# In the wide projection GpSimd makes the low part of each weight piece's second half, and VectorE makes five convolution taps behind each half

## The chip, the cores and the metric

One Trainium2 chip, one of its NeuronCores. The metric is the device time of one execution in microseconds; the time of a kernel is the median of its runs.

## What is computed

Two transformer-like blocks run one after the other on 256 tokens of width 1024 in float32. The first block puts 16 meta tokens in front, and has a feed-forward (width 2816), a mixer with two kinds of attention, and a second feed-forward. The second block starts with a modulated norm and a wide projection, from which a gated linear recurrence and a causal depthwise convolution are fed. Then it looks up rows of two tables of 16384 experts. The part around the change is this (shapes: `u` 256x1024, `w_in` 1024x8192, `conv_w` 31x1024):

```python
u = rms_norm_2(h, norm1_g[l]) * (1 + sc1) + sh1
z = u @ w_in[l]
zq, zf, zi, zg, zca, zcb, zga, zgb = jnp.split(z, IN_SPLITS_2, axis=-1)
f = lb + (1.0 - lb) * jax.nn.sigmoid(zf.astype(jnp.float32))
o = hgrn2_chunkwise(heads(zq), heads(1.0 - f), heads(zi), heads(jnp.log(f)))
...
glu = zca * jax.nn.sigmoid(zcb)
cv = causal_depthwise_conv(glu, conv_w[l], conv_b[l])     # 31 taps on each of 1024 channels
cv = jax.nn.silu(layer_norm(cv, conv_ln_g[l], conv_ln_b[l]))
y_b = cv @ w_b[l]
```

## The kernel before

All weights come as a stream of pieces of 1 MB, each a tile of 128 partitions x 2048 columns, through a ring of four slots in SBUF. SP's queue loads piece p once the semaphore `used` stands at p - 3. It is the counter that whoever finishes last with a piece raises. Behind each load SP's queue also copies blocks of the two expert tables into one table of pairs (`pair_up`: two copies of 512 KB within DRAM), one block a piece in the wide projection and two a piece in the gate pieces. The gathers at the end wait for all of them.

**Split products.** Most products are made in three passes. A weight half (128x1024) is split into a high part, which ScalarE makes by a copy to fp32r (`high`, line 826), and a low part, the half less its high part. TensorE multiplies high by high, high by the activations' low part and low by high (lines 2094 to 2096), 24 matmuls for a half. There are buffers for four halves, so ScalarE's high part of half n waits until TensorE has finished half n - 4 (`half_used`). TensorE waits with `parts_ready` for `lo_done` at the first half of a piece and for `used` at the second, which is raised by the low part of that second half. In the feed-forwards VectorE makes the low part of the first half (`low`, line 1291) and GpSimd that of the second (line 739).

**The wide projection.** It is 16 pieces `z` and 4 pieces `zi`. The first two pieces are computed from tokens that are not normalised yet; GpSimd makes the low part of their second halves. For the 18 other pieces VectorE makes both low parts, with `z_low(n)` (line 1571): n even is the first half, n odd the second. The first two of these stand between the steps of the norm (`norm(3, ...)`, lines 1328 to 1339), the others in a loop over n from 2 to 35. From n = 3 on each turn of the loop also takes three or four convolution taps (`conv(3 + n % 2)`, line 1619: one multiply-add over 128x256 with two operands in SBUF and a weight per partition). There are 240 taps over four pairs of channel tiles, behind two first taps for each pair (line 1614). At four turns `unit_made` makes the product of two projected parts that the convolution reads (line 1605). ScalarE evicts each finished half of the projection (line 1048) and makes a high part behind it.

**Gate pieces and levels.** TensorE's order here is written out by hand. It runs 12 gate pieces in plain float32 (line 2487) between the eight levels of the recurrence (`level`, line 2502), then sums over the channels for the layer norm (lines 2531 and 2537) behind levels 4 and 5. VectorE's order is a level's operands (`level_in`, lines 1649 to 1660), the mask of the level before (`level_out`, line 1672) and taps: 24 behind level 0, 26 behind each of levels 1 to 3, and the rest (22) behind level 4. GpSimd fills `suf` (line 774) and makes one product (line 777) between its last low part of the projection and this stage.

Of the kernel before, what the change touches and what calls it, by code (L numbers as in the profile page):

```python
# [24 lines left out]
ALU = mybir.AluOpType  # L25
# [24 lines left out]
RING = 4  # L50
BLOCKS = 16
PIECE = BLOCKS * P
HALF = PIECE // 2
# [37 lines left out]
FFN_P = FT + FT * KT // BLOCKS  # L91
PARTS = [("ffn1", FFN_P), ("w_in", 8), ("w_out", 4), ("ffn2", FFN_P), ("z", 16), ("zi", 4), ("z_gate", 12),
         ("w_b", 4), ("w_a", 4), ("w_out_2", 4), ("wq", 8)]
BASE = {}
# [68 lines left out]
def runs(base, n, peel=0):  # L163

    at, out = base, []
    while at < base + n:
        left = base + n - at
        if at % RING == 0 and left >= 2 * RING and at - base >= peel:
            out.append((at, left // RING))
            at += left // RING * RING  # L170
        else:
            out.append((at, 0))
            at += 1
    return out


def each_piece(eng, base, n, body, peel=0):

    for at, turns in runs(base, n, peel):
        if not turns:  # L180
            body(at, at % RING, at // RING)
            continue
        with eng.Fori(0, turns) as i:
            for slot in range(RING):
                body(i * RING + (at + slot), slot, i + at // RING)


def program(nc, a, out):
    ctx = ExitStack()
    with ctx:  # L190
        def sb(name, shape, dt=F32):
            return ctx.enter_context(nc.sbuf_tensor(name, shape, dt))

        def sem(name):
            return ctx.enter_context(nc.semaphore(name))
# [9 lines left out]
        ada = sb("ada", [P, 48])  # L205
        lb = sb("lb", [P, 6, KT])
        gain1 = sb("gain1", [P, KT])
# [7 lines left out]
        ring = sb("ring", [P, RING, PIECE])  # L215
# [13 lines left out]
        def view(*shape):  # L229
            n = int(np.prod(shape))  # L230
            assert spot[0] + n <= ARENA, (spot[0], n)
            v = arena[:, spot[0]:spot[0] + n]
            spot[0] += n
            names = "abcd"[:len(shape)]
            if len(shape) == 1:
                return v
            return v.rearrange(f"p ({' '.join(names)}) -> p {' '.join(names)}",
                               **dict(zip(names, shape)))

        def parts(name, *shape):  # L240

            t = nc.alloc_sbuf_tensor_at(name, [P] + list(shape), F32R, offset=arena_at + 4 * spot[0])
            view(*shape)
            return t[:, :, :], t[:, :, :].bitcast(F32)
# [5 lines left out]
        def V(name, k=0, n=1):  # L250
            return cols[:, COL[name] + k:COL[name] + k + n]
# [11 lines left out]
        w_hi, w_hi_f = parts("w_hi", 4, HALF)  # L263
        w_lo, _ = parts("w_lo", 4, HALF)
# [53 lines left out]
        z = view(4, KT, SEQ)  # L318
# [80 lines left out]
        used = sem("weights_used")  # L399
# [30 lines left out]
        hi_done = sem("hi_done")  # L430
        lo_done = sem("lo_done")
# [129 lines left out]
        def half_number(part, piece, e):  # L561

            return (piece - GAPS[part]) * 2 + e

        def w_parts(part):

            return (late_hi, late_lo, late_hi_f) if part == 2 else (w_hi, w_lo, w_hi_f)
# [156 lines left out]
        def _(pool):  # L724
# [5 lines left out]
            def low(k, piece, slot, e):  # L730

                half = slot % 2 * 2 + e
                pool.wait_ge(hi_done, half_number(k, piece, e + 1))
                if e:
                    pool.wait_ge(lo_done, piece + (1 - GAPS[k]))
                    if isinstance(piece, int) and piece == BASE["w_b"]:
                        pool.wait_ge(used, piece)
                _, lo, hi = w_parts(k)
                pool.tensor_tensor(lo[:, half, :], ring[:, slot, e * HALF:(e + 1) * HALF], hi[:, half, :], ALU.subtract  # L739
                                   ).then_inc(used if e else lo_done, 1)  # L740
# [22 lines left out]
            piece = BASE["ffn2"]  # L763
            half = piece % 2 * 2 + 1
# [3 lines left out]
            pool.wait_ge(used, piece)  # L768
            pool.wait_ge(first_low, 1)
            pool.sem_inc(used, 1)  # L770
            each_piece(pool, piece + 1, FFN_P + 1, lambda piece, slot, turn: low(1, piece, slot, 1))

            pool.wait_ge(half_used, half_number(1, BASE["z"] + RAW, 0))
            pool.memset(suf[:, :, :], 1.0).then_inc(suf_set, 1)
# [502 lines left out]
        def _(dve):  # L1277
# [9 lines left out]
            def low(k, piece, slot):  # L1287

                half = slot % 2 * 2
                dve.wait_ge(hi_done, half_number(k, piece, 1))  # L1290
                dve.tensor_tensor(w_lo[:, half, :], ring[:, slot, 0:HALF], w_hi_f[:, half, :], ALU.subtract).then_inc(lo_done, 1)  # L1291
# [28 lines left out]
            def norm(n, gain, shift=None, between=()):  # L1320

                c = NORM_COLS[n]
                w = c.stop - c.start

                def u_low(k):
                    dve.wait_ge(u_hi_done, KT * n + k + 1)
                    if shift is None:
                        dve.tensor_tensor(u_lo[:, k, 0:w], u[:, k, 0:w], u_hi_f[:, k, 0:w], ALU.subtract).then_inc(u_lo_done, 1)
                    else:
                        dve.scalar_tensor_tensor(u_lo[:, k, 0:w], u[:, k, 0:w], shift(k), u_hi_f[:, k, 0:w], ALU.add, ALU.subtract  # L1330
                                                 ).then_inc(u_lo_done, 1)

                dve.wait_ge(sqrt_done, n + 1)
                dve.reciprocal(rstd[:, 0:w], rstd[:, 0:w]).then_inc(rstd_done, 1)
                if n == 1:
                    low(0, BASE["w_in"] + 2, (BASE["w_in"] + 2) % RING)
                dve.wait_ge(rstd_done, n + 1)
                for k in range(KT):
                    dve.scalar_tensor_tensor(u[:, k, 0:w], h[:, k, c], gain(k), rstd[:, 0:w], ALU.mult, ALU.mult
                                             ).then_inc(u_done if shift is None else u_scaled, 1)  # L1340
                    if k >= 2:
                        u_low(k - 2)
                    for at, part in between:
                        if at == k:
                            part()
                for k in range(KT - 2, KT):
                    u_low(k)
# [212 lines left out]
            then(dve.scalar_tensor_tensor(gain1[:, :], ada[:, 8:16], 1.0, V("norm1", 0, KT), ALU.add, ALU.mult), ada_done)  # L1560
            ffn(1, lambda k: gain1[:, k:k + 1])

            def z_low(n):

                piece, e = BASE["z"] + 2 + n // 2, n % 2
                slot = piece % RING
                half = slot % 2 * 2 + e
                dve.wait_ge(hi_done, half_number(1, piece, e + 1))
                if n == 1:
                    dve.wait_ge(used, piece)  # L1570
                dve.tensor_tensor(w_lo[:, half, :], ring[:, slot, e * HALF:(e + 1) * HALF], w_hi_f[:, half, :], ALU.subtract
                                  ).then_inc(used if e else lo_done, 1)

            norm(3, lambda k: gain1[:, k:k + 1], lambda k: ada[:, k:k + 1], between=[(1, lambda: z_low(0)), (4, lambda: z_low(1))])

            dve.wait_ge(ada_mm, 2)
            for n in range(2 * RAW):
# [23 lines left out]
            def unit_made(pair):  # L1601

                both = slice(2 * pair, 2 * pair + 2)
                dve.wait_ge(z_ev, 4 * (pair + 1))
                dve.tensor_tensor(pad_glu[:, both, PAD:PAD + SEQ], z[:, 0, both], z[:, 1, both], ALU.mult).then_inc(pad_done, 1)

            def conv(n):

                for at in range(tap[0], min(tap[0] + n, KT // 2 * TAPS)):
                    pair, step = divmod(at, TAPS)  # L1610
                    if step == 0:
                        dve.wait_ge(pad_done, pair + 1)
                        for m in range(2 * pair, 2 * pair + 2):
                            dve.tensor_scalar(cv[:, m, :], pad_glu[:, m, 0:SEQ], V("conv_w", m), V("conv_b", m), ALU.mult, ALU.add
                                              ).then_inc(conv_step, 1)
                    j, e = step // 2 + 1, step % 2
                    m = 2 * pair + e
                    dve.wait_ge(conv_step, pair * (2 * CONV_K) + 2 * (j - 1) + e + 1)
                    dve.scalar_tensor_tensor(cv[:, m, :], pad_glu[:, m, j:j + SEQ], V("conv_w", j * KT + m), cv[:, m, :],  # L1619
                                             ALU.mult, ALU.add).then_inc(conv_step, 1)  # L1620
                tap[0] += n

            for n in range(2 * (BASE["z_gate"] - BASE["z"] - 2)):
                if n >= 2:
                    z_low(n)
                if n % 4 == 3 and n // 4 < KT // 2:
                    unit_made(n // 4)
                if n >= 3:
                    conv(3 + n % 2)

            def blocks(x, b, e):

# [173 lines left out]
            def without(chains, rests):  # L1806

                for (v, _, src), rest in zip(chains, rests):
                    step(dve.match_replace(rest, v[:, 0:8], src, -3.0e38))
# [1046 lines left out]
```

## Time and profile before

| | before |
|---|---|
| median of 3 runs | 1588.83 us (1588.33 to 1591.2) |
| profiled execution, span from first to last instruction | 1588.5 us |
| TensorE busy | 1468.6 us, 92% |
| VectorE busy | 1057.5 us, 67% |
| GpSimd busy | 568.3 us, 36% |
| ScalarE busy | 546.7 us, 34% |
| mean granted TensorE clock | 0.976 of full |
| wide projection | about 598 to 720 us |
| gate pieces and levels | about 720 to 847 us |

No time of the profiled execution other than its span was recorded; the span is 0.3 us under the median of the runs. Times inside the profile count from its first instruction. Matmuls overlap in the pipeline and their recorded durations overlap too, so that the pace of TensorE is read from the distance between starts. The same holds, less strongly, for VectorE: a 479 ns tap follows the one before it after 395 ns.

### The profile page before, as it was taken

How to read it: one execution, taken by the hardware profiler on the slowest of the kernel's cores; microseconds unless marked ns; L12 is line 12 of the kernel's file. 1: busy time of each engine (PE TensorE's matmuls, PEld its weight loads, DVE VectorE, ACT ScalarE, POOL GpSimd, SP SyncE). 2: the span in 40 equal slices, each digit the busy share in tenths (PEclk: the TensorE clock that was granted, in tenths of full speed). 3: DMA queues.
4: the chain of work that ended last, by engine and by line, in shares of the span. 5: the costliest groups of instructions: out<-in, count | busy, mean ns of one | idle time of the engine just before them, and what ended most of it. 6: DMA issues, size and time to landing. Idle time of an engine off the chain costs nothing.

```text
span 1588.5 us, 22804 instructions
## 1 busy us (share of the span) xinstructions
PE 1468.6 (92%) x8300; PEld 1127.3 (71%) x8300; DVE 1057.5 (67%) x2176; ACT 546.7 (34%) x1129; POOL 568.3 (36%) x383
## 2 busy tenths in 40 slices
PE   8999999999999999999999999898989897788687
PEld 7999997767999999999989994444444343333233
DVE  6655376776744328998984567785858585858556
ACT  5434353463544436452116242221212121212113
POOL 2455337220344441001001325455545445544442
PEclk9999999999999999999999999999999999989999
DMA  9888958997999997999955959999999999999996
GB/s 361 306 332 316 350 212 346 309 328 250 399 367 371 378 369 285 383 391 341 362 198 212 401 206 366 428 426 427 426 428 426 427 427 427 427 427 427 426 427 282
DMA packets 99814, 571.91 MB, mean 360 GB/s; under 512 B 11536, under 2 KB 11664, under 8 KB 50448
## 3 DMA queue, kind: packets, MB, share of 16 engines
q1 hardware_dynamic: 61056, 298.15, 50.9%
q0 software_dynamic: 37520, 268.47, 40.3%
q10 hardware_dynamic: 1152, 4.16, 0.7%
q8 instruction: 52, 0.85, 0.2%
q14 instruction: 34, 0.28, 0.0%
HBM read 569.67 MB, written 135.27 MB: 444 GB/s over the span
## 4 chain that ended last, share of the span: by engine, by line
PE 54%; DMA 24%; DVE 11%; SPq 5%; POOL 3%; issue 2%; ACT 1%; ACTq 0%; DVEq 0%; POOLq 0%
DMA arena<-pairs,eidx 15%; PE ps L2710 12%; PE ps L2096 8%; PE ps L2094 8%; PE ps L2095 8%; DMA ring<-pairs,eidx 6%; DVE arena L1619 3%; SPq L649 3%; PE ps L2183 2%; PE ps L2181 2%; PE ps L2182 2%; SPq L648 2%; POOL w_lo L739 2%; DMA arena<-in_ada 2%; PE ps L2601 2%
## 5 line engine op out<-in xcount | busy, mean ns | idle before, releaser
L2710 PE MATMUL ps<-arena 128*128 128x512 f32 x912 | 431.7, 627 | 82.3 <-ACT arena L1238 82.3
L2710 PEld LDWEIGHTS ps<-arena 128*128 128x128 f32 x912 | 178.0, 200 | 320.9 <-issue 205.5
L1948 DVE CUSTOM_DVE_ANT_0 arena<-arena 128x1024 f32<-128x1024 f32 x228 | 275.7, 1224 | 157.4 <-DMA arena<-pairs,eidx 157.3
L806 POOL DMA_INDIRECT arena<-pairs,eidx x227 | 269.1, 1185 | 288.5 <-PE ps L2710 244.8
L739 POOL TENSOR_TENSOR w_lo<-ring,w_hi 128x1024 fp32r<-128x1024 f32 x76 | 207.8, 2736 | 260.1 <-DVE w_lo L1291 176.1
L2094 PE MATMUL ps<-u_hi,w_hi 128*128 128x256 f32 (+1 forms) x912 | 259.5, 285 | 3.4 <-POOL w_lo L739 2.2
L2096 PE MATMUL ps<-u_hi,w_lo 128*128 128x256 f32 (+1 forms) x912 | 259.5, 285 | 0.0
L2095 PE MATMUL ps<-u_lo,w_hi 128*128 128x256 f32 (+1 forms) x912 | 259.1, 284 | 0.0
L826 ACT ACTIVATE w_hi<-ring 128x1024 fp32r<-128x1024 f32 x188 | 197.8, 1056 | 149.9 <-PE ps L2183 71.2
L2094 PEld LDWEIGHTS ps<-u_hi,w_hi 128*128 128x128 f32 x912 | 172.1, 189 | 5.1 <-issue 3.1
L2096 PEld LDWEIGHTS ps<-u_hi,w_lo 128*128 128x128 f32 x912 | 172.3, 189 | 0.0
L2095 PEld LDWEIGHTS ps<-u_lo,w_hi 128*128 128x128 f32 x912 | 171.5, 188 | 0.0
L1291 DVE TENSOR_TENSOR w_lo<-ring,w_hi 128x1024 fp32r<-128x1024 f32 x71 | 89.5, 1260 | 81.2 <-ACT w_hi L826 81.1
L1232 ACT ACTIVATE arena<-arena 128x4 f32<-128x4 f32 (+1 forms) x73 | 15.0, 206 | 350.4 <-DVE arena L1948 350.4
L1238 ACT ACTIVATE arena<-con,arena 128x128 f32<-128x128 f32 x256 | 82.8, 391 | 124.1 <-DVE arena L1972 116.9
L1619 DVE SCALAR_TENSOR_TENSOR arena<-arena,cols 128x256 f32<-128x256 f32 x240 | 98.3, 478 | 0.0
L2183 PE MATMUL ps<-glu_hi,w_lo 128*128 (+2 forms) x320 | 91.0, 284 | 0.0
L1374 DVE TENSOR_TENSOR arena<-arena,ps 128x272 f32<-128x272 f32 (+1 forms) x44 | 18.9, 429 | 108.3 <-PE ps L2096 105.6
L2181 PE MATMUL ps<-glu_hi,w_hi 128*128 (+2 forms) x320 | 90.8, 284 | 0.0
L2182 PE MATMUL ps<-glu_lo,w_hi 128*128 (+2 forms) x320 | 90.8, 284 | 0.0
L2487 PE MATMUL ps<-u,ring 128*128 128x256 f32 x384 | 86.7, 387 | 0.0
L1357 DVE SCALAR_TENSOR_TENSOR arena<-arena,silu_c 128x1536 f32<-128x1536 f32 x32 | 64.9, 2033 | 27.8 <-DMA arena<-in_ada 27.7
(390 smaller groups left out, 2440.4 us busy)
## 6 DMA issues: line engine op xcount, KB each, us to landing
ring<-in_stream SPq DMA_DIRECT2D x121, 1024.0 KB, 7.1
pairs<-in_peer_u SPq DMA_DIRECT2D x128, 512.0 KB, 7.8
pairs<-in_peer_v SPq DMA_DIRECT2D x128, 512.0 KB, 9.0
arena<-in_ada SPq DMA_DIRECT2D x32, 768.0 KB, 6.6
arena<-in_stream SPq DMA_DIRECT2D x8, 1024.0 KB, 10.2
arena<-pairs,eidx POOLq DMA_INDIRECT x227, 17.3
h<-in_x_t SPq DMA_DIRECT2D x2, 544.0 KB, 5.1
ring<-in_stream SPq DMA_DIRECT2D x2, 512.0 KB, 7.3
```

The source lines that it names most:

```text
L739: pool.tensor_tensor(lo[:, half, :], ring[:, slot, e * HALF:(e + 1) * HALF], hi[:, half, :], ALU.subtract).then_inc(used if e else lo_done, 1)
L806: pool.indirect_dma_start(slot_of(n), None, pairs, own).then_inc(landing(n)[0], 16)
L826: act.activation(w_parts(k)[0][:, half, :], ring[:, slot, e * HALF:(e + 1) * HALF], ACT.Copy).then_inc(hi_done, 1)
L1619: dve.scalar_tensor_tensor(cv[:, m, :], pad_glu[:, m, j:j + SEQ], V("conv_w", j * KT + m), cv[:, m, :], ALU.mult, ALU.add).then_inc(conv_s ...
L1948: dve.tensor_tensor_reduce(row, row, hf[:, n % HEAD_ROWS // TOPK, :], 1.0, 0.0, ALU.mult, ALU.add, dots[:, n % HEAD_ROWS:n % HEAD_ROWS + 1 ...
L2094: pe.matmul(dst, hi[:, half, block], x[0][:, b, 0:w], start=(b == 0), stop=False)
L2095: pe.matmul(dst, hi[:, half, block], x[1][:, b, 0:w], start=False, stop=False)
L2096: mm = pe.matmul(dst, lo[:, half, block], x[0][:, b, 0:w], start=False, stop=(b == KT - 1))
L2181: pe.matmul(ps[:, m, 0:w], w_hi[:, half, block], hi, start=first, stop=False)
L2182: pe.matmul(ps[:, m, 0:w], w_hi[:, half, block], lo, start=False, stop=False)
L2183: mm = pe.matmul(ps[:, m, 0:w], w_lo[:, half, block], hi, start=False, stop=False)
L2710: mm = pe.matmul(ps[:, Y_BANKS[j // TOPK] + half, :], diag[:, n % DIAGS, :], slot_of(n)[:, D + half * 512:D + half * 512 + 512], start=(hd ...
```

## The change

GpSimd's loop of low parts for second halves goes on from the second piece of the projection to the last (`zi` included). `z_low` is gone; VectorE makes the first half's low part with `low`, one in the norm and one in every second turn of the loop, and takes five taps in each turn instead of three or four. The rest of the order is as it was; the calls of `conv` in the level stage ask for the same counts and stop at 240 taps in all.

```diff
@@ block.gpsimd
-            each_piece(pool, piece + 1, FFN_P + 1, lambda piece, slot, turn: low(1, piece, slot, 1))
+            each_piece(pool, piece + 1, BASE["z_gate"] - piece - 1, lambda piece, slot, turn: low(1, piece, slot, 1))
@@ block.vector
-            def z_low(n):
-
-                piece, e = BASE["z"] + 2 + n // 2, n % 2
-                slot = piece % RING
-                half = slot % 2 * 2 + e
-                dve.wait_ge(hi_done, half_number(1, piece, e + 1))
-                if n == 1:
-                    dve.wait_ge(used, piece)
-                dve.tensor_tensor(w_lo[:, half, :], ring[:, slot, e * HALF:(e + 1) * HALF], w_hi_f[:, half, :], ALU.subtract
-                                  ).then_inc(used if e else lo_done, 1)
-
-            norm(3, lambda k: gain1[:, k:k + 1], lambda k: ada[:, k:k + 1], between=[(1, lambda: z_low(0)), (4, lambda: z_low(1))])
+            norm(3, lambda k: gain1[:, k:k + 1], lambda k: ada[:, k:k + 1],
+                 between=[(1, lambda: low(1, BASE["z"] + 2, (BASE["z"] + 2) % RING))])
...
             for n in range(2 * (BASE["z_gate"] - BASE["z"] - 2)):
-                if n >= 2:
-                    z_low(n)
+                if n >= 2 and n % 2 == 0:
+                    piece = BASE["z"] + 2 + n // 2
+                    low(1, piece, piece % RING)
                 if n % 4 == 3 and n // 4 < KT // 2:
                     unit_made(n // 4)
                 if n >= 3:
-                    conv(3 + n % 2)
+                    conv(5)
```

## Rows read from the trace of the kernel before

**Rows 1.** Chain that ended last, level stage: start us, us, what.

```profile
799.51 8.68 DVE arena L1619 x22
```

**Rows 2.** Stretches: length; busy PE, PEld, DVE, ACT, POOL; granted clock; DMA share; GB/s.

```profile
660.00:680.00 20.00, 20.00 (x171) 20.00 (x171) 20.00 (x37) 9.38 (x15) 0.00 (x0) 1.00 1.02 401
722.00:806.00 84.00, 84.00 (x483) 76.51 (x483) 83.48 (x147) 10.27 (x22) 1.37 (x1) 1.00 0.95 350
```

**Rows 3.** Timeline of VectorE in the projection: start us, us, engine, line, operation.

```profile
636.73 0.68 DVE L1605 TENSOR_TENSOR arena<-arena 128x512 f32<-128x512 f32 x1
637.34 1.66 DVE L1619 SCALAR_TENSOR_TENSOR arena<-arena,cols 128x256 f32<-128x256 f32 x4
638.92 1.21 DVE L1571 TENSOR_TENSOR w_lo<-ring,w_hi 128x1024 fp32r<-128x1024 f32 x1
640.06 1.27 DVE L1619 SCALAR_TENSOR_TENSOR arena<-arena,cols 128x256 f32<-128x256 f32 x3
```

**Rows 4.** Timeline of ScalarE: evictions of two successive halves.

```profile
655.88 0.39 ACT L1048 ACTIVATE arena<-ps 128x256 f32<-128x256 f32 x1 [1.51 <-PE ps L2096]
...
658.72 0.38 ACT L1048 ACTIVATE arena<-ps 128x256 f32<-128x256 f32 x1 [1.51 <-PE ps L2096]
```

**Rows 5.** Timeline of VectorE: ahead of the loop, its ends, the next stage.

```profile
617.75 0.16 DVE L1581 COPY z_shift<-ps 128x1 f32<-128x1 f32 x1 [2.05 <-PE ps L2096]
...
622.99 2.36 DVE L1571 TENSOR_TENSOR w_lo<-ring,w_hi 128x1024 fp32r<-128x1024 f32 x2
...
711.84 1.67 DVE L1619 SCALAR_TENSOR_TENSOR arena<-arena,cols 128x256 f32<-128x256 f32 x4
720.83 3.63 DVE L1649 TENSOR_TENSOR arena<-arena 128x1024 f32<-128x1024 f32 x1 [7.32 <-PE ps L2475]
...
728.60 0.73 DVE L1614 TENSOR_SCALAR arena<-arena,cols 128x256 f32<-128x256 f32 x2
```

**Rows 6.** Timeline of TensorE in the level stage.

```profile
720.53 7.07 PE L2487 MATMUL ps<-u,ring 128*128 128x256 f32 x32
...
786.69 14.03 PE L2487 MATMUL ps<-u,ring 128*128 128x256 f32 x64
800.56 3.68 PE L2502 MATMUL ps<-arena 128*128 128x64 f32 x32
804.07 2.81 PE L2531 MATMUL ps<-arena,con 128*128 128x256 f32 x12
...
810.52 4.95 PE L2502 MATMUL ps<-arena 128*128 128x64 f32 x32 [1.53 <-DVE arena L1654]
815.27 9.33 PE L2487 MATMUL ps<-u,ring 128*128 128x256 f32 x32
824.44 3.62 PE L2537 MATMUL ps<-arena,con 128*128 128x256 f32 x16
```

**Rows 7.** Two stretches, and the TensorE wait ahead of the first.

```profile
399.44 0.76 PE L2109 MATMUL ps<-arena,con 128*128 128x256 f32 x2 [2.07 <-DVE w_lo L1291]
...
400.00:408.00 8.00, 8.00 (x45) 7.37 (x44) 4.37 (x6) 3.54 (x7) 3.79 (x2) 0.79 1.01 371
...
812.00:826.00 14.00, 14.00 (x61) 12.35 (x61) 10.42 (x8) 3.64 (x4) 0.00 (x0) 0.76 0.06 9
```

**Rows 8.** VectorE beside GpSimd: timelines; by line, duration ns minimum/median/maximum.

```profile
226.10 3.48 DVE L1339 SCALAR_TENSOR_TENSOR u<-h,cols,rstd 128x272 f32<-128x272 f32 x3
...
226.48 2.38 POOL L739 TENSOR_TENSOR w_lo<-ring,w_hi 128x1024 fp32r<-128x1024 f32 x1 [11.81 <-ACT w_hi L826]
...
L1339 DVE SCALAR_TENSOR_TENSOR u<-h,cols,rstd x8: 488/490/2655, 226.1 to 232.9; 128x272 f32<-128x272 f32 x8
...
L1310 DVE SCALAR_TENSOR_TENSOR raw_lo<-h,cols,raw_hi x5: 474/480/2266, 396.0 to 402.6; 128x256 fp32r<-128x256 f32 x5
...
718.71 4.67 POOL L777 TENSOR_TENSOR arena<-arena 128x2048 f32<-128x2048 f32 x1 [99.11 <-ACT arena L1085]
```

**Rows 9.** Page, DMA issues: KB each, median us from issue to landing.

```profile
ring<-in_stream SPq DMA_DIRECT2D x121, 1024.0 KB, 7.1
```

## The prediction

> **What bounds the kernel now.** I read the chain that ended last first. Between 727 and 810 us it names nothing but VectorE, and almost all of that is convolution taps at line 1619 [rows 1]. Taken alone it says: take 49 taps out of this stretch and win 49 of them. The busy time by stretches says otherwise. From 722 to 806 us TensorE is busy for 84.00 of 84.00 us beside VectorE's 83.48, and in the wide projection, from 660 to 680 us, both are busy for 20.00 of 20.00 [rows 2]. A chain follows one of two engines that are both full. So I took a ledger of each engine, stage by stage.
>
> *Wide projection.* VectorE's order for one half piece is a low part and then three or four taps. A low part occupies it from 638.92 to 640.06, 1.14 us, and four taps from 637.34 to 638.92, 0.395 us each [rows 3]. TensorE's pace shows in ScalarE's evictions, one per half: 658.72 less 655.88 is 2.84 us, 5.7 us a piece [rows 4]. VectorE uses 2x1.14 + 7x0.395 = 5.05 us of that, and 0.6 us more where a product of two units is made. It just keeps up, so TensorE sets the end, 720.5 us. As a test of my way of adding, VectorE's loop from its first low part at 622.99 [rows 5]: 34 low parts x 1.14 = 38.8, 116 taps x 0.395 = 45.8, four products x 0.61 (636.73 to 637.34) = 2.4, three pairs of first taps x 0.73 = 2.2; together 712.2. The trace has 711.84 + 1.67 = 713.5 [rows 5], and the missing 1.3 us are short waits for ScalarE.
>
> *Gate pieces and levels.* TensorE runs from 720.53 to 807 us with no idle time in front of any row, then waits for the last tap among the averages of line 2531, and 1.53 us for VectorE's next level operand [rows 6]. Then its clock falls: 0.76 of full on average over 812 to 826 us [rows 7].
>
> **The change, part by part.** 18 second-half low parts (pieces z+2 to the last of zi) go from VectorE to GpSimd. One lies in the norm, 17 in the loop. Taps in the loop go from 116 to 33x5 = 165. The taps left for the level stage fall from 124 to 75: its calls take 24, 26 and 25, and the two last ones, of 26 and 22 before, take none.
>
> 1. *Bare VectorE time.* A piece now costs 1.14 + 10x0.395 = 5.09 us instead of 5.05. With nothing else TensorE would still pace the stage, and it would end where it does.
>
> 2. *The low part on GpSimd.* It takes 2.38 us there alone [rows 8], against TensorE's 2.84 us a half. It may start once VectorE's first half is made. TensorE then has a half to work on, so 2.4 us and a signal fit nearly within it. I add 0.1 us at the end only.
>
> 3. *What GpSimd does to VectorE.* This decides. In the second norm VectorE issues three operations of line 1339, which read two SBUF operands each, as a tap does. They begin at 226.10 and should take 1.33 us, yet take 3.48. GpSimd's low part starts at 226.48 and takes 2.38. Of the eight operations of that line the median is 490 ns and the longest 2655 [rows 8]: one was held for 2.16 us, until GpSimd had finished, while GpSimd lost nothing. It got in between two queued VectorE operations. Line 1310 shows one held for 2266 - 480 = 1786 ns. At 720.83 a VectorE product takes 3.63 us beside GpSimd's product of 718.71 to 723.38 [rows 5, 8], where a subtraction of the same shape takes 1.21 [rows 3]. Before the change GpSimd makes no low part during the taps. Afterwards each of its low parts follows directly on VectorE's, just where ten taps with two SBUF operands are queued. I take 2.16 us per piece, the nearest row by shape and by order. The ends are 1.79 and 2.38, the whole instruction.
>
> The Trainium skill has this as a rule (SBUF — State Buffer, Who interferes with whom): a VectorE instruction with two SBUF inputs and a GpSimd instruction that reads SBUF exclude one another, and the later one waits for the whole of the other. By that rule the price is up to 2.38, and the sum below would be +24.9 instead of +21.5.
>
> 4. *Sum for the projection.* The last first-half low part is ready at 623.0 + 17x1.14 (19.4) + 155 taps before it x 0.395 (61.2) + 2.4 + 2.2 + 16 holds x 2.16 (34.6) = 742.8 us. Two last halves at 2.8 and the 0.1 give 748.5, against 720.5: +28.0 us. With a hold of b us in general this is 16b - 6.7, where 6.7 is the slack that VectorE would have without holds.
>
> 5. *In the norm.* One low part (1.14) leaves, one hold (2.16) comes: VectorE is 1.0 us later. Ahead of 617.75 it has been idle for 2.05 us for a tile of TensorE's raw-token pieces [rows 5], and TensorE wants the norm's results only behind these. Hidden. Without that cover it would cost 1.0.
>
> 6. *Behind GpSimd's longer queue.* The fill of suf (1.8 us) and the product at line 777 (4.67 us [rows 8]) now stand behind its last low part. That ends near 745.3, so they end near 747.1 and 751.8. TensorE asks for the product only after gate piece 0, at 748.5 + 6.94. VectorE's last ten taps and first level operand are held by it, to about 754. TensorE wants that operand after gate piece 0 and 32 short matmuls, 10.4 us into the stage, at about 759. Hidden; without that cover some 5 us.
>
> 7. *SP's queue.* A piece counts as used when GpSimd's low part is done, about 2.6 us after VectorE's. The load it frees takes 7.1 us at the median [rows 9] and is wanted two pieces later, over 11 us, and pieces come slower than before. The copies of table rows behind each load move with it. Nothing.
>
> 8. *Level stage.* The 49 saved taps are 49x0.395 = 19.4 us of VectorE. But TensorE is contiguous up to the averages of line 2531: 804.07 plus 16 matmuls x 0.217 (13.87/64, from 786.69 to 800.56) is 807.5, and level 5 starts at 810.52 [rows 6]. Only these 3.0 us can close. If they do, the fall of the clock behind them should go too: level 5 takes 815.27 - 810.52 = 4.75 against 3.51 (800.56 to 804.07), and the gate piece takes 9.17 (to 824.44) against 6.94 [rows 6], 3.5 us together. Gain 6.5 us, the other 12.9 us of taps were never on TensorE's path.
>
> Sum: +28.0 - 6.5 = +21.5 us. The profiled span is 1588.5 us and the median of the runs 1588.83, 0.3 us more for what lies around it. Forecast 1610 us. In terms of b the whole change is 16b - 13.2: it breaks even at a hold of 0.83 us.
>
> **The rivals.**
> - *The holds do not fall on the taps* (GpSimd slips in beside them). Step 3 is zero, TensorE paces as before, the 6.5 us remain: 1582 us, faster. It needs b under 0.83; every overlap of such a pair that I found shows 1.79 or more. 0.07.
> - *The chain view is right about the level stage.* All 19.4 us come back: 1588.5 + 28.0 - 19.4 = 1597. Against it stand 84.00 busy us of 84. 0.09.
> - *The clock.* TensorE would idle some 1.7 us a piece. After a wait of 2.07 us at 399.44 the clock over 400 to 408 is 0.79 [rows 7], 1.7 us lost, which the next gap would absorb, since VectorE sets the pace. If each gap brought a fall as costly as the one after 810 (3.5 us), a piece would take 5.7 + 3.5 = 9.2 against 7.4: 16x1.8 = 28 us more, up to 1638. It decides from 1.7 us lost a piece. 0.09.
> - *The taps hold GpSimd instead.* Its low part waits until VectorE runs out of ready work; then 2.4, two halves of TensorE (5.7) and ScalarE's next high part (1.4) stand in line, 9.5 us a piece: 16x3.8 = 61, less 6.5, is 1643. The start at 226.48 between queued operations speaks against it. 0.04.
>
> **How the numbers follow.** My forecast has 0.71, and its own range is 1604 (b = 1.79) to 1614 (b = 2.38). The range 1600 to 1619 takes in its errors, half of the chain rival's way and a few unabsorbed falls of the clock. It leaves out the rivals' far ends, about 0.2. 0.2% of this time, 3.2 us, is about what a measurement here can tell from no change. Faster 0.08, within 0.02, slower 0.90.
>
> **What would show it.** Line 1619 keeps its 479 ns median, but one tap behind every GpSimd low part takes about 2.6 us; line 739 appears 18 times more at 2.4 to 2.8 us. Wide-projection evictions come at 2.84 and about 4.5 us in turn. TensorE starts gate piece 0 near 748.5. Behind it, no wait before lines 2531 and 2502 and a clock of 1.00 there. I am wrong if taps are not held, if TensorE's row in the level stage shortens, or if the clock falls through the projection.

## The result

The changed kernel takes 1609.21 us (median of 4 runs, 1608.09 to 1610.28) against 1588.69 us, a ratio of 1.013 with a 95% interval from 1.0115 to 1.0144. It is slower by 20.5 us, where 1610 us and "slower" were forecast. Its profiled execution has a span of 1607.9 us, 19.4 more than that of before; its own time was 1609.71 us, so 1.8 us lie around the span. The 0.3 us of the forecast stood between a span and the median of other executions.

Ahead of the projection the two executions differ by 2.2 us that the change has nothing to do with: GpSimd's last low part before the 18 starts at 602.85 us before and at 600.65 us after. So stages are measured from that start, and the level stage from TensorE's first gate matmul to its first product of line 2548 (2539 after).

Behind the level stage the executions differ once more, 741.4 us to the end before and 743.0 after. The eight experiments' traces below have 741.8 to 744.4 us there, whatever their edit, so I don't put this down to the change.

| stage | before | after | difference |
|---|---|---|---|
| projection, from that low part to gate piece 0 | 117.68 us (to 720.53) | 144.07 us (to 744.72) | +26.4 |
| level stage | 126.53 us (to 847.06) | 120.16 us (to 864.88) | -6.4 |

Together the stages make +20.0 us, the spans +19.4 and the medians +20.5.

The timeline of VectorE after (start us, us, operation) answers to [rows 3, 5]. Line 1291 is its low part and 1609 the tap:

```profile
615.96 2.18 DVE L1574 TENSOR_SCALAR u<-u,ada 128x256 f32<-128x256 f32 x8
...
641.11 1.22 DVE L1291 TENSOR_TENSOR w_lo<-ring,w_hi 128x1024 fp32r<-128x1024 f32 x1
642.24 6.19 DVE L1609 SCALAR_TENSOR_TENSOR arena<-arena,cols 128x256 f32<-128x256 f32 x10
648.36 1.21 DVE L1291 TENSOR_TENSOR w_lo<-ring,w_hi 128x1024 fp32r<-128x1024 f32 x1
...
723.30 1.21 DVE L1291 TENSOR_TENSOR w_lo<-ring,w_hi 128x1024 fp32r<-128x1024 f32 x1
724.44 6.17 DVE L1609 SCALAR_TENSOR_TENSOR arena<-arena,cols 128x256 f32<-128x256 f32 x10
730.54 1.21 DVE L1291 TENSOR_TENSOR w_lo<-ring,w_hi 128x1024 fp32r<-128x1024 f32 x1
...
738.92 10.57 DVE L1609 SCALAR_TENSOR_TENSOR arena<-arena,cols 128x256 f32<-128x256 f32 x10
```

Ten taps should take 3.95 us and take 6.12 (642.24 to 648.36). A piece is 7.25 us long. Less 1.135 for the low part, start to start, and 3.95 for the taps, 2.16 us are left, which are neither. GpSimd's timeline has its half of it, a low part that starts 0.16 us behind the first of those taps and takes 2.58 us, 0.2 more than alone [rows 8]; I put these down to the tap that was running:

```profile
642.40 2.58 POOL L739 TENSOR_TENSOR w_lo<-ring,w_hi 128x1024 fp32r<-128x1024 f32 x1 [5.27 <-DVE w_lo L1291]
649.65 2.58 POOL L739 TENSOR_TENSOR w_lo<-ring,w_hi 128x1024 fp32r<-128x1024 f32 x1 [4.67 <-DVE w_lo L1291]
...
739.14 2.51 POOL L739 TENSOR_TENSOR w_lo<-ring,w_hi 128x1024 fp32r<-128x1024 f32 x1 [4.73 <-DVE w_lo L1291]
741.60 1.80 POOL L774 MEMSET arena<- 128x2048 f32 x1
743.37 4.66 POOL L777 TENSOR_TENSOR arena<-arena 128x2048 f32<-128x2048 f32 x1
```

TensorE's side stands in the stretches (length, then busy PE, PEld, DVE, ACT, POOL, clock, DMA share, GB/s). In [rows 2] it was busy for 20.00 of 20.00 us:

```profile
640.00:660.00 20.00, 14.92 (x118) 14.31 (x117) 20.00 (x29) 6.65 (x10) 7.67 (x3) 0.97 0.77 293
660.00:680.00 20.00, 16.59 (x129) 16.17 (x128) 20.00 (x35) 7.49 (x12) 5.23 (x3) 0.94 0.71 259
```

Who waited for whom, from 606 to 870 us (us in total, times, longest), names only VectorE's low parts, never GpSimd's, as a cause of any length for TensorE:

```profile
PE ps L2085 <- DVE w_lo L1291: 15.6, 10, 2.6
PE ps L2464 <- DVE w_lo L1291: 6.1, 4, 2.0
PE ps L2085 <- ACT arena L1048: 0.5, 1, 0.5
```

The level stage, TensorE's timeline after, beside [rows 6]:

```profile
824.75 3.68 PE L2493 MATMUL ps<-arena 128*128 128x64 f32 x32
828.27 3.67 PE L2522 MATMUL ps<-arena,con 128*128 128x256 f32 x16
831.77 3.68 PE L2493 MATMUL ps<-arena 128*128 128x64 f32 x32
835.29 7.12 PE L2478 MATMUL ps<-u,ring 128*128 128x256 f32 x32
842.25 3.62 PE L2528 MATMUL ps<-arena,con 128*128 128x256 f32 x16
```

No wait ahead of the averages or of level 5; level 5 takes 3.52 us instead of 4.75, the gate piece 6.96 instead of 9.17. Everything else in the stage has kept its length, though VectorE has 49 taps less to do.

### The profile page after: what moved, and what is told of

Its sections match the earlier page's. It is cut to its first block, busy times and chain, and to the rows that moved or that the text cites. A ratio compares the mean times of both kernels' runs of the same rounds, so it can differ in the third digit from the quotient of the medians.

```text
span 1607.9 us, 22845 instructions
## 1 busy us (share of the span) xinstructions
PE 1465.7 (91%) x8300; PEld 1124.8 (70%) x8300; DVE 1072.6 (67%) x2158; ACT 546.7 (34%) x1129; POOL 615.9 (38%) x401
## 4 chain that ended last, share of the span: by engine, by line
PE 52%; DMA 24%; DVE 13%; SPq 5%; POOL 3%; issue 2%; ACT 1%; ACTq 0%; POOLq 0%; DVEq 0%
DMA arena<-pairs,eidx 15%; PE ps L2701 12%; PE ps L2085 6%; PE ps L2086 6%; PE ps L2087 6%; DVE arena L1609 6%; DMA ring<-pairs,eidx 6%; PE ps L2478 5%; SPq L649 3%; PE ps L2174 2%; PE ps L2172 2%; PE ps L2173 2%; DMA arena<-in_ada 2%; POOL w_lo L739 2%; SPq L648 2%
## 5 line engine op out<-in xcount | busy, mean ns | idle before, releaser
L2701 PE MATMUL ps<-arena 128*128 128x512 f32 x912 | 427.4, 622 | 81.9 <-ACT arena L1238 81.6
L739 POOL TENSOR_TENSOR w_lo<-ring,w_hi 128x1024 fp32r<-128x1024 f32 x94 | 254.3, 2707 | 350.4 <-DVE w_lo L1291 253.7
L2085 PEld LDWEIGHTS ps<-u_hi,w_hi 128*128 128x128 f32 x912 | 172.8, 189 | 22.2 <-DVE w_lo L1291 13.0
L1291 DVE TENSOR_TENSOR w_lo<-ring,w_hi 128x1024 fp32r<-128x1024 f32 x89 | 111.3, 1250 | 81.5 <-ACT w_hi L826 81.4
L1609 DVE SCALAR_TENSOR_TENSOR arena<-arena,cols 128x256 f32<-128x256 f32 x240 | 135.7, 635 | 0.0
```

What stands on the lines that cost most here:

```text
L2085: pe.matmul(dst, hi[:, half, block], x[0][:, b, 0:w], start=(b == 0), stop=False)
L2701: mm = pe.matmul(ps[:, Y_BANKS[j // TOPK] + half, :], diag[:, n % DIAGS, :], slot_of(n)[:, D + half * 512:D + half * 512 + 512], start=(hd ...
```

## The experiments

Each kernel was timed beside runs of the kernel before on the same chip, whose medians there were 1589.89 us (the first four) and 1590.26 us (the last four).

**Only the taps.** VectorE makes both low parts as before and takes five taps behind each.

```diff
# the kernel before
                 if n >= 3:
-                    conv(3 + n % 2)
+                    conv(5)
```

> VectorE makes both low parts as before, but takes five taps behind each half; GpSimd makes none of the 18. Hold theory: no holds here, VectorE is the bound by its bare work: 34 low parts at 1.14, 160 taps at 0.395 ahead of the last half and 4.6 us of other work from 623.0 on give 729.6, plus one half of TensorE, 732.4 against 720.5, so +12; the level stage gives 6.5 back; 1594 to 1595 us, and no tap over 0.5 us. Load theory (more taps in the projection are themselves what costs, wherever the low part is made): about as slow as the changed kernel, 1609 us. Chain theory for the level stage (all 49 taps come back, 19.4 us): 1581.

1596.36 us, ratio 1.0038 (1.0025 to 1.0052). The projection takes 129.6 us, +12.0; the level stage 120.16, -6.4. VectorE's timeline: low part and five taps follow every 3.12 us. No tap of the loop is held except one of the very last five, by GpSimd's product of line 777, which comes at 726.43 us and takes 4.75. TensorE doesn't wait for those.

```profile
641.89 1.22 DVE L1571 TENSOR_TENSOR w_lo<-ring,w_hi 128x1024 fp32r<-128x1024 f32 x1
643.03 2.06 DVE L1619 SCALAR_TENSOR_TENSOR arena<-arena,cols 128x256 f32<-128x256 f32 x5
645.01 1.22 DVE L1571 TENSOR_TENSOR w_lo<-ring,w_hi 128x1024 fp32r<-128x1024 f32 x1
...
726.56 6.48 DVE L1619 SCALAR_TENSOR_TENSOR arena<-arena,cols 128x256 f32<-128x256 f32 x5
```

More taps do cost here, since 6.24 us a piece is over TensorE's 5.7, but that is less than half of the change's cost. This run beats the changed kernel by 13 us: GpSimd's help is worse than none.

**Only GpSimd's low part.** The changed kernel with three or four taps behind each half.

```diff
# the changed kernel
                 if n >= 3:
-                    conv(5)
+                    conv(3 + n % 2)
```

> The changed kernel with three or four taps a half as before. Hold theory: 17 holds of 2.16 us remain; 623.0 + 19.4 + 108 taps at 0.395 (42.7) + 4.6 + 34.6 = 724.3 for the last first-half low part, 730.0 with TensorE's two halves, against 720.5; the level stage as before, and 1.3 us are saved where the fill of suf no longer lies on VectorE's scalings: 1597 us. Load theory: VectorE has 1.1 us less to do a piece than before, so the stage ends as before: 1587 to 1589. Latency theory (GpSimd's 2.4 us arrive too late for TensorE at the second half): 1609, since latency does not depend on the taps.

1598.7 us, ratio 1.0045 (1.0029 to 1.0061). The projection takes 125.2 us (to 726.65), +7.6, and the level stage 2.4 us more than before, where none was expected. Here the product of step 6 isn't hidden: it falls on VectorE's last taps of the loop. VectorE's next taps start 7.3 us into the level stage (733.96 less 726.65) instead of 6.5, and TensorE waits 1.78 us for the last of them instead of 0.97. Level 5 then takes 6.49 us instead of 4.75, at a clock of 0.73 of full from 820 to 835 us.

```profile
814.78 1.13 PE L2522 MATMUL ps<-arena,con 128*128 128x256 f32 x4 [1.78 <-DVE arena L1609]
817.45 6.69 PE L2493 MATMUL ps<-arena 128*128 128x64 f32 x32 [1.54 <-DVE arena L1645]
823.94 9.21 PE L2478 MATMUL ps<-u,ring 128*128 128x256 f32 x32
```

In the projection VectorE had 1.1 us a piece less to do than before and is still the bound:

```profile
651.84 1.22 DVE L1291 TENSOR_TENSOR w_lo<-ring,w_hi 128x1024 fp32r<-128x1024 f32 x1
652.98 5.00 DVE L1609 SCALAR_TENSOR_TENSOR arena<-arena,cols 128x256 f32<-128x256 f32 x7
657.91 1.21 DVE L1291 TENSOR_TENSOR w_lo<-ring,w_hi 128x1024 fp32r<-128x1024 f32 x1
```

6.07 us a piece, less 1.135 and seven taps (2.77), leaves 2.17 again. The load theory (no loss) and the latency theory (1609) both fall.

**The same place, but GpSimd only writes.** The second halves' low product is left out here.

```diff
# the changed kernel, GpSimd, pieces z+2 to the end of zi
-                pool.tensor_tensor(lo[:, half, :], ring[:, slot, e * HALF:(e + 1) * HALF], hi[:, half, :], ALU.subtract
-                                   ).then_inc(used if e else lo_done, 1)
+                pool.memset(lo[:, half, :].bitcast(F32), 0.0).then_inc(used, 1)
```

> The changed kernel, where GpSimd fills the low part of the second halves of the 18 pieces with zeros instead of subtracting: it writes the same 1024 columns and reads nothing, so the second halves' low product is left out. Hold theory by reads: taps are not held, VectorE has 5.1 us a piece against TensorE's 5.7, the stage ends with TensorE as before, and the level stage gives 6.5 back and the moved fill of suf about 1: 1581 us. If a write of GpSimd holds VectorE too: a fill takes about 0.9 us, 16x0.7 less 13.2 from 1588.8 is about 1587, with taps of 1.2 us. Theory that any work of GpSimd in that place costs, by its signals: 1600 or more.

1580.61 us, ratio 0.9941 (0.9921 to 0.996). A row by line (duration ns minimum/median/maximum) has no held tap among 240, and VectorE's and GpSimd's timelines show fills that fall into the taps and do nothing to them:

```profile
L1614 DVE SCALAR_TENSOR_TENSOR arena<-arena,cols x240: 460/477/485, 621.3 to 771.2; 128x256 f32<-128x256 f32 x120
```

```profile
661.40 1.21 DVE L1296 TENSOR_TENSOR w_lo<-ring,w_hi 128x1024 fp32r<-128x1024 f32 x1
662.54 4.04 DVE L1614 SCALAR_TENSOR_TENSOR arena<-arena,cols 128x256 f32<-128x256 f32 x10
666.50 1.21 DVE L1296 TENSOR_TENSOR w_lo<-ring,w_hi 128x1024 fp32r<-128x1024 f32 x1
```

```profile
662.74 0.96 POOL L740 MEMSET w_lo<- 128x1024 f32 x1 [4.14 <-DVE w_lo L1296]
667.83 0.95 POOL L740 MEMSET w_lo<- 128x1024 f32 x1 [4.14 <-DVE w_lo L1296]
```

The piece is 5.10 us long for VectorE, a hold of zero, and TensorE paces again: the projection takes 116.46 us and the level stage 120.16. All waits and signals of the change are still there, so these are not what costs.

**Half the width.** GpSimd's low part over 512 of the 1024 columns in those 18 halves; the others keep what the buffer held.

```diff
# the changed kernel, GpSimd, pieces z+2 to the end of zi: w = 512
-                pool.tensor_tensor(lo[:, half, :], ring[:, slot, e * HALF:(e + 1) * HALF], hi[:, half, :], ALU.subtract
+                pool.tensor_tensor(lo[:, half, 0:w], ring[:, slot, e * HALF:e * HALF + w], hi[:, half, 0:w], ALU.subtract
```

> The changed kernel, where GpSimd makes the low part of only the first 512 of 1024 columns in those 18 second halves; the rest of that product uses what the buffer held. Hold theory: the hold is as long as GpSimd's instruction less 0.2 us, so about 1.0 to 1.1 us; 16 x (2.16 - 1.05) = 17.8 us less than the changed kernel's 1609.2: 1591 us, with held taps of 1.5 us. If a hold costs by number, not by length: 1609. Load theory: 1609.

1592.05 us, ratio 1.0006 (0.9993 to 1.0019). GpSimd's instruction now takes 1.47 us beside the taps:

```profile
714.23 1.21 DVE L1292 TENSOR_TENSOR w_lo<-ring,w_hi 128x1024 fp32r<-128x1024 f32 x1
715.37 5.08 DVE L1610 SCALAR_TENSOR_TENSOR arena<-arena,cols 128x256 f32<-128x256 f32 x10
720.37 1.22 DVE L1292 TENSOR_TENSOR w_lo<-ring,w_hi 128x1024 fp32r<-128x1024 f32 x1
```

6.14 - 1.135 - 3.95 = 1.06 us of hold. The cost follows the length of the instruction, not the number of them: 16 x (2.16 - 1.06) = 17.6 us less. Measured are 17.6 in the projection (126.42 us against 144.07) and 17.2 on medians of separate sets of runs (1609.21 to 1592.05). The hold is 0.42 us shorter than the instruction at full width (2.58) and 0.41 at half width (1.47). So a fill of 0.96 us, if it held taps as a reader does, would hold for about 0.5 us (an estimate from these two), and the run before this one shows none.

**Short last taps.** The kernel before, with the last 49 taps on 2 of 256 columns; most of their arithmetic is left out.

```diff
# the kernel before
-                    dve.scalar_tensor_tensor(cv[:, m, :], pad_glu[:, m, j:j + SEQ], V("conv_w", j * KT + m), cv[:, m, :],
+                    w = SEQ if at < 191 else 2
+                    dve.scalar_tensor_tensor(cv[:, m, 0:w], pad_glu[:, m, j:j + w], V("conv_w", j * KT + m), cv[:, m, 0:w],
```

> The kernel before, with the last 49 of the 240 taps done on 2 of their 256 columns, so most of their arithmetic is left out and the rest of the order stays. They lie behind levels 2 to 4. Ledger theory: TensorE has only 3.0 us of waits and 3.5 us of slow clock to give back there: 1582.4 us. Chain theory: VectorE's time comes back in full, 49 x about 0.3 us: 1574.

1583.81 us, ratio 0.9956 (0.994 to 0.9971). The projection is as before (117.7 us), the level stage takes 120.16 us: the ledger's 6.4, and nothing of the rest.

```profile
804.13 3.67 PE L2532 MATMUL ps<-arena,con 128*128 128x256 f32 x16
807.64 3.68 PE L2503 MATMUL ps<-arena 128*128 128x64 f32 x32
```

With the change, the level stage has this length too, and with every experiment that takes those taps out.

**Taps in idle time.** VectorE waits for 7.3 us between the loop and the level stage [rows 5]. 16 taps go there.

```diff
# the kernel before, behind the loop over n
+            conv(16)
```

> The kernel before with 16 more taps between the loop's end (713.5 us) and VectorE's next wait (720.8 us), where it is idle. Only the order changes. Ledger theory: the last call of taps falls from 22 to 6, TensorE's averages and level 5 follow without a wait: 1588.8 - 6.5 = 1582.3 us. Chain theory: 16 x 0.395 = 6.3 us, 1582.5, the same here; the two are told apart by the run with short last taps. If the product of GpSimd at 718.7 us (line 777) holds the extra taps: up to 2.4 us later into the level stage, absorbed by its slack.

1580.65 us, ratio 0.9935 (0.9915 to 0.9955), faster than both kernels. The stages account for 6.4 of the 9.6 us: projection 117.65 us, level stage 120.16. The profiled execution was the slowest of the four (1588.41 us) and can't show the rest.

```profile
802.88 3.68 PE L2504 MATMUL ps<-arena 128*128 128x64 f32 x32
806.40 3.67 PE L2533 MATMUL ps<-arena,con 128*128 128x256 f32 x16
809.90 3.68 PE L2504 MATMUL ps<-arena 128*128 128x64 f32 x32
```

The added taps also met GpSimd's product, and here the product is the one that waits: it starts among twelve queued taps and takes 6.29 us instead of 4.67, while none of the 240 taps takes more than 485 ns. VectorE's next operation, the first level operand, then stands until the product is done.

```profile
717.99 4.84 DVE L1619 SCALAR_TENSOR_TENSOR arena<-arena,cols 128x256 f32<-128x256 f32 x12
723.15 5.26 DVE L1651 TENSOR_TENSOR arena<-arena 128x1024 f32<-128x1024 f32 x1 [0.33 <-PE ps L2477]
...
721.04 6.29 POOL L777 TENSOR_TENSOR arena<-arena 128x2048 f32<-128x2048 f32 x1 [99.13 <-ACT arena L1085]
```

**Late fill.** In the changed kernel line 1574's scalings take 2.18 us; the same took 3.42 us before, from 618.16, beside GpSimd's fill of suf at 617.78, which the change moved behind the projection. So that fill alone was moved. Before, the scalings of line 1584, the fill of line 774, and TensorE's only wait of the projection (us in total, times, longest):

```profile
618.16 3.42 DVE L1584 TENSOR_SCALAR u<-u,ada 128x256 f32<-128x256 f32 x8
...
617.78 1.82 POOL L774 MEMSET arena<- 128x2048 f32 x1 [12.54 <-PE ps L2096]
...
PE ps L2094 <- DVE w_lo L1571: 1.0, 1, 1.0
```

```diff
# the kernel before, GpSimd
-            pool.wait_ge(half_used, half_number(1, BASE["z"] + RAW, 0))
+            pool.wait_ge(half_used, half_number(1, BASE["z"] + 8, 0))
             pool.memset(suf[:, :, :], 1.0).then_inc(suf_set, 1)
```

> The kernel before, where GpSimd fills suf three pieces later, away from VectorE's eight scalings of u (line 1584), which took 3.42 us beside the fill and 2.18 us without it in the changed kernel. Theory that the fill holds the scalings: they take 2.18 us, the wait of 1.0 us that TensorE has at 624 us goes: 1587.8. Rival: the difference of those two executions is by chance, and the time stays 1588.8 with scalings of 3.4 us.

RAW is 2, so the edit moves the fill by six pieces, not three; it starts at 647.03 us.

1589.65 us, ratio 0.9998 (0.9984 to 1.0012): no difference that the times can tell. The profile can:

```profile
613.34 2.19 DVE L1584 TENSOR_SCALAR u<-u,ada 128x256 f32<-128x256 f32 x8
```

The scalings take 2.19 us, and the projection 116.46 us instead of 117.68. The hold is real and worth 1.2 us in the stage; that it shortens the kernel isn't shown by the times.

**Both.** 16 taps in the idle time and the late fill.

> Both: 16 taps in VectorE's idle time and the late fill. 1588.8 - 6.5 - 1.0 = 1581.3 us by the ledger, faster than both kernels.

1581.56 us, ratio 0.9949 (0.9932 to 0.9967). Projection 116.46 us, level stage 120.16, 7.6 us together. It is faster than both kernels and not to be told from the taps in idle time alone (1580.65).

## Why the prediction was right, and where it was off

*Ledger instead of chain.* The chain put the level stage on VectorE [rows 1]. Shown wrong twice: the change took 49 taps (19.4 us) out of it and the stage became 6.4 us shorter, and so it did when those taps were cut by themselves. 6.5 had been worked out, 3.0 of waits and 3.5 of clock.

*Step 3, the hold.* Taken as 2.16 us from one row of another stage [rows 8]; measured 2.16 in the changed kernel, 2.17 with fewer taps, 1.06 at half width, 0 with a write. The whole instruction would be 2.38; the 0.2 less I read as GpSimd's work under the end of the running tap, which no run tests. The first of the 16 holds fell on two scalings of line 1604 instead of a tap. The rule that a GpSimd instruction must read SBUF to hold an operation with two SBUF operands (the Trainium skill: SBUF — State Buffer, Who interferes with whom) was borne out for the taps by the write-only run, 485 ns at most.

*Step 4, the sum.* Forecast +28.0 for the projection. From VectorE's first low part in the loop (619.56, before 622.99) to gate piece 0 it is 125.16 against 97.54 us, +27.6.

*Steps 5 and 7* held. From GpSimd's last common low part to the end of VectorE's wait for the tile it is 14.90 us before (617.75) and 14.91 after (615.56), so what the norm lost stayed hidden. No engine waited for the load of a weight piece.

*Step 6* left out something. The fill of suf was costed only where it goes, behind the longer queue, and not where it leaves. It had held VectorE's eight scalings for 1.2 us, and TensorE waited 1.0 us for the low part behind these. So the projection is only 26.4 us longer and not 27.6. The other half of the step held: ten taps and their holds end at 749.4, VectorE's first level operand is ready at 750.6, and TensorE takes it up only at 755.15, without a wait.

*The clock rival.* From 620 to 740 us TensorE idled for 22.2 us, about 1.4 a piece where 1.7 were foreseen. The clock fell once, behind a wait of 1.90 us at 657.5: 0.97 on average from 640 to 660 and 0.94 from 660 to 680. In between, matmuls start 0.21 us apart (661.03 to 661.25) instead of 0.12, the pace of the lower of its two levels, 1.2 GHz of 2.4. From 680 us to the end of the projection every stretch has 1.00, waits and all. VectorE's pace stayed the same, 7.25 us for a piece without a product of units, so this one fall went into the idle time. That it came once and not in each gap was a matter of 0.09 in the forecast, and the runs don't show what decides it.

*The taps hold GpSimd instead.* Not with any low part, but GpSimd's product did stand behind queued taps in the two runs with taps in idle time. The order that the forecast took from [rows 8] is no rule.

*The total.* The 0.3 us around the span are not the same kind of distance as the 1.8 of the changed kernel, but they only carry the median of before over and add nothing to the difference. Taken by stages the miss is 1.6 us in the projection and 0.1 in the levels: +20.0 against a forecast of +21.5. The medians show +20.5, half a microsecond more than the stages. So 1610 is closer to 1609.2 than its steps deserve, and that part is luck.

Left open: why taps in idle time gained 9.6 us by the medians and 6.4 by the stages. The interval, 7.2 to 13.5 us, leaves 6.4 out. It rests on four executions between 1578.77 and 1588.41 us. The run with both edits holds the same taps and gained 8.7 (5.2 to 10.8), where its stages give 7.6. So chance is likely, but it isn't shown.

## What to carry to other kernels

Before work goes to GpSimd, ask what VectorE will run beside it: GpSimd read SBUF, VectorE's work had two SBUF operands, and VectorE stood for nearly the whole instruction, so 1.14 us taken off it cost 2.16. In these runs such work was free only where VectorE waited anyway, as in the norm. And when the chain names one engine, look whether the other is full too: only its idle rows can be won, which here was a matter of filling 7 idle us with 16 taps.

## What the runs showed of the hardware

- A low part of GpSimd gets in behind the tap that runs, although ten taps are queued. From 627 us on all 16 of the changed kernel take 2.51 to 2.59 us, and all 16 with fewer taps likewise. It isn't a rule for all GpSimd work: with taps in idle time the product of line 777 took 6.29 us (6.30 with both edits) and let the queued taps pass first, while directly behind the fill, at 743.37 in the changed kernel, the same product got in among taps. What decides is open.
- A fill by GpSimd, which reads nothing, left two-operand taps alone (477 ns median, 485 at most) and yet held VectorE's one-operand scalings: 3.42 us against 2.19 for eight. A low part of GpSimd, which reads, held scalings too: the first one in the loop (VectorE and GpSimd after) falls on two of them, which take 2.69 us instead of 0.73 [rows 5].

```profile
621.43 2.69 DVE L1604 TENSOR_SCALAR arena<-arena,cols 128x256 f32<-128x256 f32 x2
...
620.87 2.78 POOL L739 TENSOR_TENSOR w_lo<-ring,w_hi 128x1024 fp32r<-128x1024 f32 x1 [12.74 <-ACT w_hi L826]
```

- A product of GpSimd over 2048 columns (4.66 us) held the last taps of the changed kernel for 4.4 us in one piece: the ten taps at 738.92 took 10.5 us, 2.16 of it for the low part.
